# Attention in rounds of two items, on a hybrid decoder layer (one core)

## The chip, the cores and the metric

The kernel runs on one core of one Trainium2 chip. The metric is the device time of one execution in microseconds (us). The engines are TensorE (PE in the rows; PEld is its weight load), VectorE (DVE), ScalarE (ACT), GpSimd (POOL) and SyncE (SP). They run their own instruction streams and wait for each other by semaphores.

## The reference, cut to what matters

```python
x = x + 0.5 * swiglu(rmsnorm(x, norm_ffn1), ffn1_w_in, ffn1_w_out)
x = x + hybrid_mixer(rmsnorm(x, norm_mix), ...)
x = x + 0.5 * swiglu(rmsnorm(x, norm_ffn2), ffn2_w_in, ffn2_w_out)   # then the final RMSNorm
# hybrid_mixer: h @ w_in gives queries, keys, values and gates; then
y_nsa = g_c * softmax(q kc) vc + g_s * softmax(q ks) vs + g_w * softmax(q kw) vw   # 8 heads, 2 groups
y_dil = sum over 3 dilation groups of alpha * softmax(q_d k_d) v_d                 # 4 heads
merged = g_m0 * (y_nsa @ w_branch_nsa) + g_m1 * (y_dil @ w_branch_dil)
out = merged @ w_out
```

512 tokens, model width 1024, feed-forward width 2816, head width 64, everything float32.

## The kernel before

**Products.** Every large product (projections, feed-forward, merge) is made in three passes of split operands: each float32 operand is held as a rounded high part and a low part, and `three_pass` (L1362 to 1370) adds high by high, high by low and low by high into one PSUM bank. ScalarE makes the high part of each unit of weights (`act_split`, L698 to 709), VectorE the low part in two halves (`dve_split`, L956 to 966). Two slots of weights alternate; SyncE loads a unit when the split before it is done. The attention's own products are plain float32 on parts of the array: scores as tiles of 64x32 (`pe_scores`, L1553 to 1602), transposes of the probabilities on the full 128x128 array (`pe_transpose_probs`, L1604 to 1629), values as tiles of 128x64 (`pe_values`, L1640 to 1674). The rows show a float32 product on part of the array as two instructions.

**Items.** The attention runs over a list of 33 items. 24 are ("nsa", head, branch, query tiles): for each of four heads, query tiles (0, 1), (2,) and (3,), each for the two branches. One is ("cmp", 0), the compressed branch of all heads at once, at index 4. 8 are ("dil", pair, class). The number of probability blocks that are transposed is 6 for (0, 1) and (2,), and 8 for (3,), cmp and dil. Items alternate between two buffers of scores, of statistics and of probabilities. All values of a head (of a pair of dilated heads) add up in PSUM bank 6; `act_y` (L832 to 837) copies the bank to `y` when the head ends, and the first `pe_values` of the next head waits for `y_read`.

**One item on the engines.** `pe_scores` makes the scores; `dve_prepare` adds the mask and finds the row's top (L1151); `act_exp` takes the exponentials (L802 to 815); `dve_factor` forms the row's factor (reciprocal, gate) and scales the probabilities (L1191 to 1220); `pe_transpose_probs` transposes them into banks 4 and 5; `act_copy_probs` copies them to SBUF (L826, L830); `pe_values` multiplies by the values.

**Fills.** What is left of the projection (chunks 13 to 39) is spread between the items: FILL gives each item a part of one chunk, PIECES are halves or quarters of a chunk. A chunk of kind "n" (the dilated values, chunks up to 23) is 24 products of 256 columns, a chunk of kind "t" (queries, keys, merge gates, from 24) is 24 products of 512 columns. From chunk 13 on all use PSUM bank 7. A chunk's first product waits until VectorE has read the chunk before it (`dve_chunk`, L1102 to 1122, by `proj_read`).

**Order.** The order on each engine is written out by hand in `pe_attend`, `dve_attend` and `act_attend`. On TensorE, item n is: transpose n, scores n+2, values n-1, fill n. On VectorE: read the chunk that fill n-1 ended, factor n+1, prepare n+2, then a half of a weight split if SPLITS has one. On ScalarE: copy n, exponentials n+2, then the head's copy, then a weight split. GpSimd rotates queries and keys (RoPE) of each chunk that VectorE has read (`pool_rope`).

Of the kernel before, what the change touches and what calls it, by code (L numbers as in the profile page):

```python
# [34 lines left out]
P = 128  # L35
T = 512
# [6 lines left out]
DH = 64  # L43
# [58 lines left out]
def build(nc, x, positions, norm_ffn1, ffn1_w_in, ffn1_w_out, norm_mix, w_in, cmp_pos, cmp_w1, cmp_w2,  # L102
# [3 lines left out]
    with outer:  # L106
# [46 lines left out]
        with ExitStack() as scope:  # L153
# [4 lines left out]
            v_cmp = sb("v_cmp", [P, 2, DH], F32, scope)  # L158
# [87 lines left out]
        MIX0 = FU  # L246
# [101 lines left out]
        ITEMS = []  # L348
        for hh in range(HPG):
            ITEMS += [("nsa", hh, i, qts) for qts in ((0, 1), (2,), (3,)) for i in range(2)]  # L350
        ITEMS.insert(4, ("cmp", 0))
        N_NSA = len(ITEMS)
        LAST_OF = [ITEMS.index(("nsa", hh, 1, (TT - 1,))) for hh in range(HPG)]
        for hp in range(2):
# [12 lines left out]
        def ends_pair(n):  # L367

            if n < N_NSA:
                return LAST_OF.index(n) if n in LAST_OF else None  # L370
            return HPG + (n - N_NSA) // CLS if (n - N_NSA) % CLS == CLS - 1 else None
# [82 lines left out]

        PIECES = [piece for c in range(N_PRE, len(CH)) for piece in pieces_of(c)]
        N_QKV = sum(c < N_CH3 for c, _, _ in PIECES)
        QKV_STEPS, LAST_STEP = N_NSA, len(ITEMS) - 1
        FILL, done = {}, 0
        for n in range(-1, len(ITEMS)):
            if done == len(PIECES):  # L460
                break
            goal = (N_QKV * (n + 1) / QKV_STEPS if n < QKV_STEPS else
                    N_QKV + (len(PIECES) - N_QKV) * (n + 1 - QKV_STEPS) / (LAST_STEP - QKV_STEPS))
            count = 2 if n == -1 else min(4, max(1, round(goal - done)))
            took = [piece for piece in PIECES[done:done + count] if piece[0] == PIECES[done][0]]
            FILL[n] = (took[0][0], (took[0][1], took[-1][2]))
            done += len(took)

        def filled(n):

            c, part = FILL.get(n, (0, (0, 0)))
            return c if part[1] == KD else None
# [10 lines left out]
        for n in FILL:  # L483
            if filled(n) is not None and ends_unit(filled(n)):
                unit = CH[filled(n)][1] + 2
                wanted = min([m for m in FILL if CH[FILL[m][0]][1] == unit], default=n + 3)
                for half in range(2):
                    SPLITS.setdefault(n + 1 + half + (wanted > n + 3), []).append((unit, half))

        def by_class(name):  # L490

# [20 lines left out]
        def splits_y(n):  # L512

            return n - N_NSA - 2 if 0 <= n - N_NSA - 2 < 5 else None
# [305 lines left out]
        def act_copy_probs(act, n):  # L820
            it, pt = ITEMS[n], probs_t_of(n)
            act.wait_ge(trans_psum, n + 1)
            wait_probs_t_free(act, n)
            both = pt[:, 0:2 * T].rearrange("p (g k) -> p g k", g=2)
            if it[0] == "cmp":
                nc.scalar.activation(cmp_probs_t[:, :].rearrange("p (g k) -> p g k", g=2), ps[:, 4:6, :],  # L826
                                     ACT.Copy).then_inc(pt_act, 1)
            else:
                nk = width_of_item(it) if it[0] == "nsa" else T
                nc.scalar.activation(both[:, :, 0:nk], ps[:, 4:6, 0:nk], ACT.Copy).then_inc(pt_act, 1)  # L830

        def act_y(act, n):  # L832
            act.wait_ge(pv_psum, n + 1)
            src, dst = ps[:, 6, :], y[:, ends_pair(n), :]
            if n >= N_NSA:
                src, dst = src.rearrange("p (r i) -> p r i", r=CLS), dst.rearrange("p (i r) -> p r i", r=CLS)
            nc.scalar.activation(dst, src, ACT.Copy).then_inc(y_read, 1)
# [8 lines left out]
        def act_split_y(act, c):  # L846
            act.wait_ge(y_read, c + 1)
            act.wait_ge(scores_psum, N_NSA + CLS)
            nc.scalar.activation(y_parts[c][0][:, :], y[:, c, :], ACT.Copy).then_inc(y_hi_ready, 1)

        def act_attend(act, a, b):
            for n in range(a, b):
                act_copy_probs(act, n)
                if n + 2 < b:
                    act_exp(act, n + 2)
                if n > a and ends_pair(n - 1) is not None:
                    act_y(act, n - 1)
                c = filled(n - 1)
                if c is not None and ends_unit(c):
                    act_split(act, MIX0 + CH[c][1] + 2)  # L860
                if splits_y(n) is not None:
                    act_split_y(act, splits_y(n))
            act_y(act, b - 1)
            act_split_y(act, 5)

# [357 lines left out]
        def dve_split_y(dve, c):  # L1223
            dve.wait_ge(y_hi_ready, c + 1)
            V.tensor_tensor(y_parts[c][1][:, :], y[:, c, :], y_parts[c][0][:, :].bitcast(F32),
                            ALU.subtract).then_inc(y_lo_ready, 1)

        def dve_attend(dve, a, b):
            dve.wait_ge(gate_ready, 1)
            dve_factor(dve, a)  # L1230
            for n in range(a, b):
                c = filled(n - 1)
                if c is not None:
                    dve_chunk(dve, c)
                if n + 1 < b:
                    dve_factor(dve, n + 1)
                if n + 2 < b:
                    dve_prepare(dve, n + 2)

                for unit, half in SPLITS.get(n, ()):  # L1240
                    dve_split(dve, MIX0 + unit, half=half)
                if splits_y(n - 1) is not None:
                    dve_split_y(dve, splits_y(n - 1))
            for unit, half in SPLITS.get(b, ()):
                dve_split(dve, MIX0 + unit, half=half)

        def dve_final(dve):
            sums, var, std, inv, t = (last_stats[:, at:at + n] for at, n in ((0, 8), (8, 4), (12, 4), (16, 4), (20, 4)))
# [382 lines left out]

        def pe_cmp_values(hh, opens):
            rows = slice(hh * NC, hh * NC + NC)
            for at, w in ((0, T),) if opens else ((0, 3 * P), (3 * P, P)):
                for g in range(2):
                    last = mm(ps[g * DH:g * DH + DH, 6, at:at + w], v_cmp[rows, g, :],
                              cmp_probs_t[rows, g * T + at:g * T + at + w], start=opens, stop=False)
            return last

        def pe_values(pe, n):  # L1640
# [41 lines left out]

        def pe_attend(pe, a, b):
            pe_fill(pe, -1)
            for n in range(a, b):
                pe_transpose_probs(pe, n)
                if n + 2 < b:
                    pe_scores(pe, n + 2)
                late = n > a + 1 and ITEMS[n - 1][0] == "cmp"
                if n > a and not late:  # L1690
                    pe_values(pe, n - 1)
                if n in FILL:
                    pe_fill(pe, n)
                if late:
                    pe_values(pe, n - 1)

            pe.wait_ge(lo_ready, MIX0 + U_GM[2] + 1)
            pe.wait_ge(proj_read, len(CH))
            pe_merge_gate(pe, 2, 0)
            pe_values(pe, b - 1)  # L1700
            pe_merge_gate(pe, 2, 1)
# [132 lines left out]
```

## Time and profile before

| | |
|---|---|
| median of 3 runs | 1178.85 us (1176.39 to 1179.44) |
| profiled execution: time, span | 1176.46 us, 1174.7 us |
| busy share of the span | PE 99%, DVE 47%, ACT 33%, POOL 13% |
| granted TensorE clock | 0.999 |
| attention with its fills | 444.69 to 665.96 us of the span |

A row of the timeline has the start in us from the beginning of the span, the duration, the engine, the line of the kernel, the operation with its tiles (written<-read) and shapes, the count where equal instructions are merged, and in brackets how long the engine had been idle and who ended it. Products of TensorE overlap: from one start to the next is the time that one costs, and its own duration is longer. Starts have two decimals.

### The profile page before, as it was taken

The page shows a single profiled execution, that of the slowest core. Times are in us where ns is not written, and L with a number is a line of the kernel's source. Part 1 is how long each engine was busy: PE and PEld are TensorE (multiplying, and loading weights), DVE is VectorE, ACT ScalarE, POOL GpSimd, SP SyncE. Part 2 cuts the span into 40 slices and gives each one's busy share as a digit, 9 for nine tenths or more (in the row PEclk, how much of TensorE's full clock was granted, in tenths as well). Part 3 has the DMA queues.
Part 4 walks back from the last instruction along what each step waited for, and adds up shares of the span by engine and source line. Part 5 has one row for each costly group of instructions (what it writes and reads, how often), then busy time and mean ns, then how long its engine had stood idle before and what let it go on. Part 6 is the DMA issues. An engine that isn't in the chain of part 4 may idle for free.

```text
span 1174.7 us, 16419 instructions
## 1 busy us (share of the span) xinstructions
PE 1162.2 (99%) x6677; PEld 952.8 (81%) x6677; DVE 549.8 (47%) x834; ACT 391.8 (33%) x515; POOL 158.3 (13%) x190
## 2 busy tenths in 40 slices
PE   8999999999999999999999999999999999999997
PEld 6888888888888987777778888888888888888886
DVE  6444344363223467656664444653544444432123
ACT  6322323332223234443436422233523232321112
POOL 1000000000111472356661000021000000000000
PEclk9999999999999999999999999999999999999999
DMA  7332332323335931243231233333333333222221
GB/s 229 108 99 80 107 107 76 92 74 99 99 98 134 207 88 42 60 86 66 57 81 30 73 99 90 108 108 90 108 107 92 86 107 103 78 105 77 103 72 73
DMA packets 191716, 111.46 MB, mean 95 GB/s; under 512 B 31984, under 2 KB 184992, under 8 KB 191664
## 3 DMA queue, kind: packets, MB, share of 16 engines
q1 hardware_dynamic: 187104, 104.97, 32.9%
q0 software_dynamic: 4400, 5.61, 1.8%
q8 instruction: 38, 0.62, 0.2%
q10 hardware_dynamic: 160, 0.14, 0.0%
q14 instruction: 14, 0.11, 0.0%
HBM read 105.71 MB, written 2.10 MB: 92 GB/s over the span
## 4 chain that ended last, share of the span: by engine, by line
PE 96%; DVE 2%; ACT 1%; DMA 0%; issue 0%; SPq 0%; ACTq 0%; DVEq 0%
PE ps L1367 23%; PE ps L1368 22%; PE ps L1369 22%; PE ps L1504 3%; PE ps L1503 3%; PE ps L1505 3%; PE ps L1441 3%; PE ps L1442 3%; PE ps L1443 3%; PE ps L1580 2%; PE ps L1657 2%; PE ps L1628 2%; PE ps L1599 1%; DMA x_nat<-in_x 0%; PE ps L1623 0%; PE ps L1673 0%
## 5 line engine op out<-in xcount | busy, mean ns | idle before, releaser
L964 DVE TENSOR_TENSOR w_lo<-w_raw,w_hi 128x2048 fp32r<-128x2048 f32 (+5 forms) x111 | 224.9, 2026 | 395.5 <-ACT w_hi L709 395.3
L1367 PE MATMUL ps<-xg_hi,w_hi 128*128 128x512 f32 x992 | 389.5, 393 | 0.7 <-DVE xg_lo L1282 0.4
L1369 PE MATMUL ps<-xg_hi,w_lo 128*128 128x512 f32 x992 | 386.3, 389 | 0.0
L1368 PE MATMUL ps<-xg_lo,w_hi 128*128 128x512 f32 x992 | 386.2, 389 | 0.0
L709 ACT ACTIVATE w_hi<-w_raw 128x2048 fp32r<-128x2048 f32 (+3 forms) x99 | 179.4, 1812 | 351.4 <-PE ps L1369 209.9
L1367 PEld LDWEIGHTS ps<-xg_hi,w_hi 128*128 128x128 f32 x992 | 186.2, 188 | 41.9 <-issue 3.7
L1369 PEld LDWEIGHTS ps<-xg_hi,w_lo 128*128 128x128 f32 x992 | 186.2, 188 | 38.9
L1368 PEld LDWEIGHTS ps<-xg_lo,w_hi 128*128 128x128 f32 x992 | 186.3, 188 | 37.7
L751 ACT ACTIVATE tmp_a<-tmp_a 128x512 f32<-128x512 f32 x44 | 27.8, 632 | 124.2 <-DVE tmp_a L1026 124.2
L1441 PE MATMUL ps<-w_hi,p_hi 128*128 128x512 f32 x176 | 69.2, 393 | 0.0
L1443 PE MATMUL ps<-w_hi,p_lo 128*128 128x512 f32 x176 | 68.6, 390 | 0.0
L1442 PE MATMUL ps<-w_lo,p_hi 128*128 128x512 f32 x176 | 68.5, 389 | 0.0
L1503 PE MATMUL ps<-p_hi,w_hi 128*128 128x512 f32 x176 | 68.5, 389 | 0.0
L1504 PE MATMUL ps<-p_lo,w_hi 128*128 128x512 f32 x176 | 68.5, 389 | 0.0
L1505 PE MATMUL ps<-p_hi,w_lo 128*128 128x512 f32 x176 | 68.5, 389 | 0.0
L635 POOL COPY sumsq<-square 128x512 f32<-128x512 f32 x2 | 1.5, 750 | 410.3 <-ACT square L740 410.3
L830 ACT ACTIVATE probs_t<-ps 128x768 f32<-128x768 f32 (+1 forms) x32 | 29.4, 917 | 66.6 <-PE ps L1628 51.2
L1034 DVE TENSOR_TENSOR p_lo<-tmp_b,p_hi 128x512 f32 (+1 forms) x44 | 30.5, 692 | 38.3 <-ACT p_hi L753 38.3
L815 ACT ACTIVATE probs<-ps,stat 128x128 f32<-128x128 f32 (+2 forms) x64 | 33.0, 525 | 33.6 <-DVE stat L1151 33.6
L649 POOL DMA_DIRECT2D tmp_a<-pool x72 | 38.6, 543 | 41.5 <-DVE pool L1121 38.6
L1367 PE MATMUL ps<-slot,w_hi 128*128 128x512 f32 x112 | 43.7, 390 | 0.2 <-DVE xT L1350 0.2
L1369 PE MATMUL ps<-slot,w_lo 128*128 128x512 f32 x112 | 43.6, 389 | 0.0
(209 smaller groups left out, 1300.3 us busy)
## 6 DMA issues: line engine op xcount, KB each, us to landing
w_raw<-in_ffn_w_in SPq DMA_DIRECT2D x86, 512.0 KB, 5.1
w_raw<-in_w_in SPq DMA_DIRECT2D x32, 512.0 KB, 5.2
w_raw<-in_ffn_w_out SPq DMA_DIRECT2D x22, 512.0 KB, 4.4
w_raw<-in_ffn_w_out SPq DMA_DIRECT2D x16, 384.0 KB, 3.6
w_raw<-in_w_in SPq DMA_DIRECT2D x24, 256.0 KB, 4.4
w_raw<-in_ffn_w_out SPq DMA_DIRECT2D x16, 320.0 KB, 4.0
w_raw<-in_w_out SPq DMA_DIRECT2D x8, 512.0 KB, 4.1
x_nat<-in_x SPq DMA_DIRECT2D x8, 256.0 KB, 4.9
```

The costliest lines, as they stand in the source:

```text
L649: pl.dma_start(tmp_a[at + i:at + i + 8, :], x[at + j:at + j + 8, :]).then_inc(swap_landed, 16)
L709: nc.scalar.activation(w_hi[:, s, 0:w], w_raw[:, s, 0:w], ACT.Copy).then_inc(hi_ready, 1)
L964: lo = V.tensor_tensor(w_lo[:, s, c], w_raw[:, s, c], w_hi[:, s, c].bitcast(F32), ALU.subtract)
L1367: mm(out, ah, bh, start=(first and i == 0), stop=False)
L1368: mm(out, ah, bl, start=False, stop=False)
L1369: last = mm(out, al, bh, start=False, stop=(final and i == len(pairs) - 1))
L1441: mm(bank, ph, wh, start=False, stop=False)
L1442: mm(bank, ph, wl, start=False, stop=False)
L1443: last = mm(bank, pl, wh, start=False, stop=(ends and i == 1))
L1503: mm(bank, ah, p_hi[:, f, :], start=(f == 0), stop=False)
L1504: mm(bank, ah, p_lo[:, f, :], start=False, stop=False)
L1505: last = mm(bank, al, p_hi[:, f, :], start=False, stop=(f == FT - 1))
```

## The change

- `pe_attend` goes over two items at a time. For even n: transpose n, fill n, transpose n+1, scores n+2, scores n+3, values n, values n+1, fill n+1. Values of an item are made in its own round, where before they came one item later.
- `dve_attend`: factor n; read the chunk that fill n-1 ended; factor n+1; both halves of weight splits; read the chunk that fill n ended; prepare n+2 and n+3.
- `act_attend`: copy n; the weight split after fill n-1; copy n+1; the head's copy if item n ends a head; exponentials n+2 and n+3; the head's copy if item n+1 ends one; the weight split after fill n.
- The compressed item moves from index 4 to 5, so that the last item of every head and pair has an even index: 6, 12, 18, 24, 28 and 32.
- FILL: a whole chunk at each n below 24 except at 14 and 15, and 18 and 19; there, and from 24 on, one quarter at even n and three at odd n. From n = 10 the chunks are of kind "t". Each even n begins a new chunk.
- `pe_cmp_values` makes two products of 512 columns in all cases, where before the first head had four of 384 and 128 columns.

```diff
--- before.py
+++ after.py
@@ -348,7 +348,7 @@
         ITEMS = []
         for hh in range(HPG):
             ITEMS += [("nsa", hh, i, qts) for qts in ((0, 1), (2,), (3,)) for i in range(2)]
-        ITEMS.insert(4, ("cmp", 0))
+        ITEMS.insert(5, ("cmp", 0))
         N_NSA = len(ITEMS)
         LAST_OF = [ITEMS.index(("nsa", hh, 1, (TT - 1,))) for hh in range(HPG)]
         for hp in range(2):
@@ -454,14 +454,10 @@
 
         PIECES = [piece for c in range(N_PRE, len(CH)) for piece in pieces_of(c)]
         N_QKV = sum(c < N_CH3 for c, _, _ in PIECES)
-        QKV_STEPS, LAST_STEP = N_NSA, len(ITEMS) - 1
+        WHOLE = (10, 12, 16, 20, 22)
         FILL, done = {}, 0
-        for n in range(-1, len(ITEMS)):
-            if done == len(PIECES):
-                break
-            goal = (N_QKV * (n + 1) / QKV_STEPS if n < QKV_STEPS else
-                    N_QKV + (len(PIECES) - N_QKV) * (n + 1 - QKV_STEPS) / (LAST_STEP - QKV_STEPS))
-            count = 2 if n == -1 else min(4, max(1, round(goal - done)))
+        for n in range(-1, len(ITEMS) - 1):
+            count = 2 if n < 10 else 4 if n - n % 2 in WHOLE else (1, 3)[n % 2]
             took = [piece for piece in PIECES[done:done + count] if piece[0] == PIECES[done][0]]
             FILL[n] = (took[0][0], (took[0][1], took[-1][2]))
             done += len(took)
@@ -483,9 +479,8 @@
         for n in FILL:
             if filled(n) is not None and ends_unit(filled(n)):
                 unit = CH[filled(n)][1] + 2
-                wanted = min([m for m in FILL if CH[FILL[m][0]][1] == unit], default=n + 3)
                 for half in range(2):
-                    SPLITS.setdefault(n + 1 + half + (wanted > n + 3), []).append((unit, half))
+                    SPLITS.setdefault(n + 2 - n % 2 + half, []).append((unit, half))
 
         def by_class(name):
 
@@ -849,17 +844,27 @@
             nc.scalar.activation(y_parts[c][0][:, :], y[:, c, :], ACT.Copy).then_inc(y_hi_ready, 1)
 
         def act_attend(act, a, b):
-            for n in range(a, b):
-                act_copy_probs(act, n)
-                if n + 2 < b:
-                    act_exp(act, n + 2)
-                if n > a and ends_pair(n - 1) is not None:
-                    act_y(act, n - 1)
-                c = filled(n - 1)
+            def split_after(n):
+                c = filled(n)
                 if c is not None and ends_unit(c):
                     act_split(act, MIX0 + CH[c][1] + 2)
-                if splits_y(n) is not None:
-                    act_split_y(act, splits_y(n))
+
+            for n in range(a, b, 2):
+                act_copy_probs(act, n)
+                split_after(n - 1)
+                if n + 1 < b:
+                    act_copy_probs(act, n + 1)
+                if n < b - 1 and ends_pair(n) is not None:
+                    act_y(act, n)
+                for nn in (n + 2, n + 3):
+                    if nn < b:
+                        act_exp(act, nn)
+                if n + 1 < b - 1 and ends_pair(n + 1) is not None:
+                    act_y(act, n + 1)
+                split_after(n)
+                for nn in (n, n + 1):
+                    if splits_y(nn) is not None:
+                        act_split_y(act, splits_y(nn))
             act_y(act, b - 1)
             act_split_y(act, 5)
 
@@ -1227,22 +1232,22 @@
 
         def dve_attend(dve, a, b):
             dve.wait_ge(gate_ready, 1)
-            dve_factor(dve, a)
-            for n in range(a, b):
-                c = filled(n - 1)
-                if c is not None:
-                    dve_chunk(dve, c)
+            for n in range(a, b, 2):
+                dve_factor(dve, n)
+                if filled(n - 1) is not None:
+                    dve_chunk(dve, filled(n - 1))
                 if n + 1 < b:
                     dve_factor(dve, n + 1)
-                if n + 2 < b:
-                    dve_prepare(dve, n + 2)
-
-                for unit, half in SPLITS.get(n, ()):
-                    dve_split(dve, MIX0 + unit, half=half)
-                if splits_y(n - 1) is not None:
-                    dve_split_y(dve, splits_y(n - 1))
-            for unit, half in SPLITS.get(b, ()):
-                dve_split(dve, MIX0 + unit, half=half)
+                for nn in (n, n + 1):
+                    for unit, half in SPLITS.get(nn, ()):
+                        dve_split(dve, MIX0 + unit, half=half)
+                    if splits_y(nn - 2) is not None:
+                        dve_split_y(dve, splits_y(nn - 2))
+                if filled(n) is not None:
+                    dve_chunk(dve, filled(n))
+                for nn in (n + 2, n + 3):
+                    if nn < b:
+                        dve_prepare(dve, nn)
 
         def dve_final(dve):
             sums, var, std, inv, t = (last_stats[:, at:at + n] for at, n in ((0, 8), (8, 4), (12, 4), (16, 4), (20, 4)))
@@ -1631,10 +1636,9 @@
 
         def pe_cmp_values(hh, opens):
             rows = slice(hh * NC, hh * NC + NC)
-            for at, w in ((0, T),) if opens else ((0, 3 * P), (3 * P, P)):
-                for g in range(2):
-                    last = mm(ps[g * DH:g * DH + DH, 6, at:at + w], v_cmp[rows, g, :],
-                              cmp_probs_t[rows, g * T + at:g * T + at + w], start=opens, stop=False)
+            for g in range(2):
+                last = mm(ps[g * DH:g * DH + DH, 6, :], v_cmp[rows, g, :], cmp_probs_t[rows, g * T:g * T + T],
+                          start=opens, stop=False)
             return last
 
         def pe_values(pe, n):
@@ -1682,17 +1686,20 @@
 
         def pe_attend(pe, a, b):
             pe_fill(pe, -1)
-            for n in range(a, b):
+            for n in range(a, b, 2):
                 pe_transpose_probs(pe, n)
-                if n + 2 < b:
-                    pe_scores(pe, n + 2)
-                late = n > a + 1 and ITEMS[n - 1][0] == "cmp"
-                if n > a and not late:
-                    pe_values(pe, n - 1)
                 if n in FILL:
                     pe_fill(pe, n)
-                if late:
-                    pe_values(pe, n - 1)
+                if n + 1 < b:
+                    pe_transpose_probs(pe, n + 1)
+                for nn in (n + 2, n + 3):
+                    if nn < b:
+                        pe_scores(pe, nn)
+                for nn in (n, n + 1):
+                    if nn < b - 1:
+                        pe_values(pe, nn)
+                if n + 1 in FILL:
+                    pe_fill(pe, n + 1)
 
             pe.wait_ge(lo_ready, MIX0 + U_GM[2] + 1)
             pe.wait_ge(proj_read, len(CH))
```

## Rows read from the trace of the kernel before

**Rows 1.** The page, part 1: busy time, share of the span, instructions.

```profile
PE 1162.2 (99%) x6677; PEld 952.8 (81%) x6677; DVE 549.8 (47%) x834; ACT 391.8 (33%) x515; POOL 158.3 (13%) x190
```

**Rows 2.** Windows: 444.69 to 598.19; busy us (instructions) by engine, clock, DMA share.

```profile
444.69:598.19 153.50, 153.50 (x1455) 117.54 (x1456) 96.41 (x262) 67.22 (x147) 77.24 (x101) 1.00 0.32 67
```

**Rows 3.** Timeline, PE, one item: start, duration, engine line, tiles, count.

```profile
539.83 0.39 PE L1369 MATMUL ps<-xg_hi,w_lo 128*128 128x512 f32 x1
540.06 0.82 PE L1628 MATMUL ps<-const,probs 128*128 128x128 f32 x6
540.80 1.09 PE L1580 MATMUL ps<-pool 64*32 64x512 f32 x16
541.82 0.88 PE L1657 MATMUL ps<-probs_t,v_nsa 128*64 128x128 f32 x12
542.63 0.50 PE L1367 MATMUL ps<-xg_hi,w_hi 128*128 128x512 f32 x1
542.97 0.40 PE L1368 MATMUL ps<-xg_lo,w_hi 128*128 128x512 f32 x1
```

**Rows 4.** Timeline, PE, another item: the two halves of scores, values, fill.

```profile
484.12 0.55 PE L1580 MATMUL ps<-pool 64*32 64x384 f32 x8
...
484.46 0.53 PE L1580 MATMUL ps<-pool 64*32 64x384 f32 x8
...
484.92 1.09 PE L1657 MATMUL ps<-probs_t,v_nsa 128*64 128x128 f32 x16
485.95 0.39 PE L1367 MATMUL ps<-w_hi,xg_hi 128*128 128x256 f32 x1
```

**Rows 5.** Timeline, PE, second feed-forward block: transposes between full-array products.

```profile
1051.14 0.60 PE L1436 MATMUL ps<-const,xT 128*128 128x128 f32 x4
1051.49 0.48 PE L1441 MATMUL ps<-w_hi,p_hi 128*128 128x512 f32 x1
1051.81 0.40 PE L1442 MATMUL ps<-w_lo,p_hi 128*128 128x512 f32 x1
```

**Rows 6.** Timeline: last product of a fill, and its bank read.

```profile
514.27 0.39 PE L1369 MATMUL ps<-xg_hi,w_lo 128*128 128x512 f32 x1
...
514.69 0.69 DVE L1121 TENSOR_TENSOR pool<-ps,rstd_row 128x512 f32<-128x512 f32 x1 [0.22 <-PE ps L1369]
```

**Rows 7.** Timeline: a bank read ends and TensorE starts again.

```profile
650.88 0.69 DVE L1119 TENSOR_TENSOR square<-ps,rstd_row 128x512 f32<-128x512 f32 x1
...
651.71 0.47 PE L1367 MATMUL ps<-xg_hi,w_hi 128*128 128x512 f32 x1 [0.24 <-DVE square L1119]
```

**Rows 8.** Timeline, ACT: a head copied, then a weight split; the fifth-group copy.

```profile
487.70 0.59 ACT L837 ACTIVATE y<-ps 128x512 f32<-128x512 f32 x1
488.18 1.92 ACT L709 ACTIVATE w_hi<-w_raw 128x2048 fp32r<-128x2048 f32 x1
...
666.07 1.09 ACT L837 ACTIVATE y<-ps 128x512 f32<-128x512 f32 x1 [5.32 <-PE ps L1673]
```

**Rows 9.** Timeline, DVE: a 256-column read; first and last of the compressed factor.

```profile
460.56 0.48 DVE L1114 TENSOR_SCALAR v_dil<-ps,rstd_col 128x256 f32<-128x256 f32 x1 [1.16 <-PE ps L1369]
460.96 1.21 DVE L1191 TENSOR_REDUCE cmp_stat<-probs 128x32 f32<-128x1024 f32 x1
...
463.11 1.23 DVE L1201 TENSOR_TENSOR probs<-probs,cmp_stat 128x1024 f32<-128x1024 f32 x1
```

**Rows 10.** Groups by shape, 444 to 665: mask-and-top, exponential, scaling (384 columns).

```profile
L815 ACT ACTIVATE probs<-ps,stat 128x384 f32<-128x384 f32 x16 | 9.1, 577 | 11.2 <-DVE stat L1151 11.2
...
L1151 DVE CUSTOM_DVE_ANT_0 ps<-ps,mask 128x384 f32<-128x384 f32 x16 | 8.6, 577 | 0.1
...
L1213 DVE TENSOR_SCALAR probs<-probs,stat 128x384 f32<-128x384 f32 x16 | 6.0, 417 | 0.3
```

**Rows 11.** Timeline: a low part of weights beside a GpSimd product.

```profile
517.85 0.14 DVE L1151 DVE_READ_ACCUMULATOR2_ANT stat<- 128x1 f32 x1
517.91 1.30 POOL L650 TENSOR_TENSOR tmp_b<-pool,cos_t 128x512 f32<-128x512 f32 x1
```

## The prediction, made before the changed kernel ran

> **What bounds the kernel now.** I read the page's first part, then the windows of the attention, then single items in TensorE's timeline, then what stands beside them on VectorE and ScalarE. TensorE is busy 99% of the span [rows 1], so no other engine's saving counts unless TensorE waits for it. In the stretch of the first 24 items it is busy for 153.50 of 153.50 us, at full clock [rows 2]: there is no wait to remove. The change can win only where TensorE is busy with less than full use, and lose where it makes it wait. Such poor use is there: where the kind of product changes, the starts stand further apart than inside a kind.
>
> **What a crossing costs.** Inside a fill, products of 512 columns start 0.23 us apart, and so does the first transpose after a fill: fill to transposes costs nothing [rows 3]. A values block of 12 instructions takes 0.81 us [rows 3], one of 16 takes 1.03 [rows 4]: 4 more cost 0.22, a product (two instructions, 128 columns) 0.11, so six are worth 0.66 and 0.15 is the fixed cost of a block. Transposes have 128 columns too; six take 0.74 to the first score [rows 3] against 0.65: 0.09 for transposes to scores. Of two equal halves of scores the first lasts 0.34 and the one before the values 0.46 [rows 4]: 0.12. The first product of a fill after values lasts 0.34 instead of 0.23 [rows 3]: 0.11. Together 0.47 us per item. The order of the changed kernel has a crossing that the attention doesn't have before, transposes to fill. Its nearest rows are in the second feed-forward block: four transposes and the product behind them take 0.35 + 0.32 = 0.67 us, as 4 x 0.11 + 0.23 does: free [rows 5].
>
> The Trainium skill (TensorEngine Tiling (Array Packing), Key Properties) says that a change of the tiling mode, unlike a change of tile, drains TensorE. The rows agree [rows 3 to 5]: only changes between 128x128, 64x32 and 128x64 cost, each about a tenth of a us.
>
> **What the change saves.** A round of two items has each paid crossing once. Before, transposes meet scores at 30 items (scores 2 to 32, but for the compressed ones, whose first product is on the full array), after at 16: 14 x 0.09 = 1.3 us. Ends of scores blocks: 31 before, 17 after (one more inside the round with the compressed scores): 14 x 0.12 = 1.7. Values blocks: 32 before, 16 after: 16 x 0.15 = 2.4. Fills (and the first gate) behind scores or values: 33 before, 16 after, since those at even n follow transposes: 17 x 0.11 = 1.9. Sum 7.3 us. That scores join scores and values join values for nothing is not shown by any row, only that halves of one block do [rows 4]; if the waits between them break the join, the two middle terms fall away and 3.2 us is left. Above it the wait of 0.24 us that is there now before a fill [rows 7] may go. Bounds 3.2 to 7.6, taken 7.3, since each wait inserted there is for work that ended long before. The compressed values cost the same: the same columns in fewer products, on an array that streams columns; 0, bounds -0.2 to 0.
>
> **What it adds: the bank read between the factors.** Fill n now starts right behind transpose n, and waits until VectorE has read the bank that fill n-1 has just filled. Before, scores and values stood between. The read starts 0.42 us after the start of the last product and lasts 0.69 [rows 6]; TensorE starts again 0.14 after such a read ends (650.88 + 0.69 = 651.57 to 651.71) [rows 7]. So the fill can begin 1.25 us after that last product's start. Unhindered it would begin at 0.23 + 5 x 0.11 + 0.03 = 0.80 with six transposes, at 1.02 with eight (the 0.03 is the step from transpose to product in [rows 5]). The wait is 0.45 or 0.23. With 512 columns: n = 14, 16, 20, 22 have six, 12, 18, 24 to 30 and the gate behind 32 have eight: 4 x 0.45 + 7 x 0.23 = 3.4 us. With 256 columns the read is 0.48 [rows 9]; with a lag shorter by the half product, 0.11, and a step of 0.12 into the transposes: 0.31 + 0.48 + 0.14 - (0.12 + 0.55 + 0.03) = 0.23 for n = 2, 8, 10, none for eight transposes: 0.7 us. At n = 0 VectorE is the late one anyway. Sum 4.1. Bounds 2.5 (TensorE starts at the read's end, without the 0.14) to 6 (VectorE not free at once). In these places nothing is queued ahead of the read on VectorE but factor n, which transpose n has waited for.
>
> **The head's copy.** The last values of a head (n = 6, 12, 18, 24, 28) are now followed at once by values n+1, which open the next head in the same bank and wait for ScalarE's copy. Before, a transpose, scores and a fill of at least 1.4 us stood between. A copy is 0.59 us for a head and 1.09 for a pair of dilated heads [rows 8]. Before it stands the product's own length, estimated 0.3 from the lag of [rows 6] less the longer product; behind it 0.14 again [rows 7]; less 0.11 that the next product costs in any case: 0.93 x 4 + 1.43 = 5.2 us. Bounds 4.2 to 6. Behind the waiting copy on ScalarE are exponentials n+2 and n+3, so factor n+2 comes later. That is still hidden: from the end of scores n+2 to the copy's end it is about 0.8 + 1.0 + 0.9 = 2.7 us; exponentials (2 x 0.58), and scaling (2 x 0.42 and 0.35 of small steps) [rows 10] need 2.5 more, 5.2; TensorE has scores, two values blocks, the wait and a fill of 2.9 to 5.5, together 6.5 or more.
>
> **The chain to the next factor.** Scores n+2 to transposes n+2: mask and top 2 x 0.58, exponentials and scaling as above [rows 10], 3.7 us. Before, more than a whole item lay over it; now scores n+3, two values blocks and fill n+1, 0.8 + 1.6 + 2.9 = 5.3 at least. Hidden, if VectorE is free when the scores are done. It isn't in round 14: there fill 14 is a quarter (1.4 us), and both halves of a weight split stand ahead of prepare 16. ScalarE makes the high part (1.92 us [rows 8]) behind copy 14, about 3.6 us after transpose 14 starts. A half took 2.46 us where it met GpSimd's rotation, which runs in this stretch, against 2.46 - 1.30 = 1.16 worked out without [rows 11]. So prepare 16 starts at 6.0 to 8.0, its probabilities are ready at 9.7 to 11.7, and TensorE comes to transpose 16 at about 10.9 (two quarters' fill, two factors, four blocks, three quarters' fill): 0 to 0.8 us, taken 0.4. The compressed item's factor takes 3.4 us (460.96 to 464.34) [rows 9] behind a bank read of 0.5, over which lie eight transposes and a fill of 24 x 0.12: 3.8 against 4.1: 0.3, bounds 0 to 0.8.
>
> The Trainium skill (SBUF — State Buffer, SBUF: two separate sides) says that VectorE and GpSimd share a port pair under an exclusive lock, and the loser blocks for a whole instruction. The rows of that stretch agree [rows 11]. By it, each half split laid onto a rotation is late by up to 1.3 us; that is the third rival below.
>
> **Sum.** -7.3 + 4.1 + 5.2 + 0.4 + 0.3 = +2.7 us. The profiled execution took 1176.46 us (span 1174.7 and 1.8 around it), which gives 1179.2. It is the fast end of the runs shown, whose median is 1178.85; on that the same sum gives **1181.6 us**. DMA loads, merge and both feed-forward blocks stay as they are: each weight unit still has one whole unit of products between its release and its use.
>
> **Rivals.** (a) *Waits at their low bounds*: -7.6 + 2.5 + 4.2 = -0.9, 1178; with both smaller than any row, down to 1174. For it: the read's and copy's lags are from one or two rows. Against: the code makes both waits certain. (b) *The blocks don't join*: the pairs of scores and of values still pay 4.1 us, net +6.8, 1185.7. Against: [rows 4]. (c) *Late chains, the slower end by one mechanism*: VectorE reaches prepare n+2 late, because both halves of a split stand ahead of it and meet the rotation. It decides once the halves end more than 7 us after the round's first transpose; price up to 1.2 us in each of rounds 14, 18, 24 and 28, which begin with a quarter's fill, net 2.3 + 4.8 = +7, 1186. In all but round 14 I find at least 1 us of cover.
>
> **How the numbers follow.** Forecast 0.60 (1179 to 1184), (a) 0.16, (b) 0.09, (c) 0.15. A measurement of this kernel tells about 0.3%, 3.5 us, from no change: 1175.3 and 1182.4 are the bounds. Of the forecast's 0.60 about 0.35 lies under 1182.4; of (a) 0.09 is under 1175.3. So faster 0.09, same 0.42, slower 0.49. The range for 8 in 10 goes from the middle of (a) to the ends of (b) and (c): 1177 to 1187.
>
> **What would show it.** In the changed trace: starts of scores n+3 and values n+1 without the extra tenth; fills at even n that begin 0.2 to 0.5 us late with VectorE's read as releaser, 14 times; five gaps of 0.9 to 1.4 us on TensorE that end with ScalarE's copy; at most two gaps that end with a scaling. It would be wrong if TensorE's busy sum in the attention doesn't fall by some 7 us, or if gaps by scalings add up to more than 2 us.

## The result

| | before | changed |
|---|---|---|
| median of 20 runs each | 1176.81 us | 1179.68 us |
| ratio changed to before | | 1.0026 (1.0017 to 1.0034) |
| profiled execution: span | 1174.7 us | 1176.2 us |

The changed kernel is slower by 0.26%, 3.1 us (2.0 to 4.0). The forecast was +2.7 us. It was laid on a median of three runs, 1178.85; twenty runs of the same kernel have 1176.81, which is why the 1181.6 stands 1.9 us above the time measured. Runs in which TensorE was granted a lower clock are longer: the kernel before took 1175.1 to 1177.2 us in its runs at 0.999 and 1178.4 to 1180.6 at 0.995. It has 0.999 in 12 of its 41 runs beside the experiments, the changed kernel in none of its 20. So a few tenths of the 3.1 us may be the clock (an estimate from these runs); nothing here separates them.

The page's first part and chain, changed kernel:

```profile
PE 1159.1 (99%) x6673; PEld 954.4 (81%) x6673; DVE 552.4 (47%) x834; ACT 391.6 (33%) x515; POOL 162.2 (14%) x190
...
PE 96%; DVE 2%; ACT 1%; issue 0%; DMA 0%; SPq 0%; ACTq 0%; DVEq 0%
```

TensorE is busy for 3.1 us less than in [rows 1], and the span is 1.5 us longer. So its idle time grows by more than its busy time falls. The windows from the first transposes to the last values, before and then changed (start:end, length, then busy time and instructions of PE, PEld, DVE, ACT, POOL, clock, DMA share, GB/s):

```profile
444.69:664.93 220.24, 220.00 (x2286) 172.47 (x2287) 134.29 (x339) 98.88 (x199) 91.76 (x116) 1.00 0.28 61
```

```profile
443.63:666.51 222.88, 217.02 (x2283) 173.97 (x2283) 137.64 (x339) 98.61 (x199) 96.55 (x117) 1.00 0.27 60
```

The attention is 2.64 us longer (222.88 - 220.24). The other 1.1 us by which the spans differ from that lie in front of it: the first transposes waited 1.25 us for VectorE's scaling in the profiled execution before, 0.34 in the changed one. The instructions up to there are the same in both kernels, so I don't count this wait to the change. That it has no part in it is not shown: the three traces with the item-by-item order have 1.25, 1.29 and 0.48, the seven with rounds 0.20 to 0.43.

The waits of TensorE, longest in total first (engine, tile and line that waited, whom for; us, times, longest), changed kernel. L1415 is of the start of the kernel; the others are new, or, L1633, now at another place:

```profile
PE ps L1640 <- ACT y L832: 2.4, 3, 0.8
PE ps L1415 <- DMA x_nat<-in_x: 1.6, 1, 1.6
...
PE ps L1677 <- ACT y L832: 1.3, 1, 1.3
PE ps L1633 <- DVE probs L1218: 1.0, 2, 0.7
PE ps L1677 <- issue: 0.7, 1, 0.7
PE ps L1372 <- DVE pool L1126: 0.7, 3, 0.2
```

L1640 and L1677 are the values that open a head, and `y` at L832 is the head's copy: 2.4 + 1.3 + 0.7 us idle at five places (the one put down to "issue" is the opening of the dilated items behind the fourth head's copy). L1372 is a fill, and `pool` at L1126 the bank read. Such idle time is counted from the modelled end of the product before, so it understates: where 0.22 is shown, the start is 0.46 late, as the next rows show.

Three places in the timeline of the changed kernel (start, duration, engine, line, tiles, count, and idle time in brackets). First the pairs of scores and of values in a round that ends no head:

```profile
497.03 1.73 PE L1585 MATMUL ps<-pool 64*32 64x384 f32 x32
498.70 1.53 PE L1661 MATMUL ps<-probs_t,v_nsa 128*64 128x128 f32 x24
500.16 0.39 PE L1372 MATMUL ps<-w_hi,xg_hi 128*128 128x256 f32 x1
```

Two values blocks of 12 take 1.46 us (498.70 to 500.16), against 2 x 0.81 apart [rows 3]: one fixed cost of 0.15 is gone. Then a head's end:

```profile
485.83 1.09 PE L1661 MATMUL ps<-probs_t,v_nsa 128*64 128x128 f32 x16
487.72 1.07 PE L1640 MATMUL ps<-square,v_cmp 32*64 32x512 f32 x4 [0.79 <-ACT y L832]
488.72 0.88 PE L1661 MATMUL ps<-probs_t,v_nsa 128*64 128x128 f32 x12
```

```profile
486.98 0.60 ACT L832 ACTIVATE y<-ps 128x512 f32<-128x512 f32 x1 [1.68 <-PE ps L1661]
```

16 values instructions hold the place for 1.89 (485.83 to 487.72), because the next head waits for the copy that runs from 486.98 to 487.58, and starts 0.14 after it. The same step where nothing is waited for, one round earlier:

```profile
474.85 1.09 PE L1661 MATMUL ps<-probs_t,v_nsa 128*64 128x128 f32 x16
475.87 1.07 PE L1640 MATMUL ps<-square,v_cmp 32*64 32x512 f32 x4
```

There it is 1.02 us, so the wait costs 0.87.

Last a fill behind six transposes, in round 14:

```profile
537.30 0.39 PE L1374 MATMUL ps<-xg_hi,w_lo 128*128 128x512 f32 x1
537.53 0.82 PE L1633 MATMUL ps<-const,probs 128*128 128x128 f32 x6
538.57 0.47 PE L1372 MATMUL ps<-xg_hi,w_hi 128*128 128x512 f32 x1 [0.22 <-DVE pool L1126]
```

```profile
537.73 0.69 DVE L1126 TENSOR_TENSOR pool<-ps,rstd_row 128x512 f32<-128x512 f32 x1 [3.76 <-PE ps L1374]
```

From the last product's start to the fill's are 1.27 us, where 0.80 would do: 0.43 to the read, 0.69 of read, 0.15 to the restart (0.42 and 0.14 in [rows 6, 7]).

### The profile page after: what moved, and what is told of

Same layout as the page of the kernel before. It is cut to its first block, busy times and chain, and to the rows that moved or that the text cites. A ratio compares the mean times of both kernels' runs of the same rounds, so it can differ in the third digit from the quotient of the medians.

```text
span 1176.2 us, 16411 instructions
## 1 busy us (share of the span) xinstructions
PE 1159.1 (99%) x6673; PEld 954.4 (81%) x6673; DVE 552.4 (47%) x834; ACT 391.6 (33%) x515; POOL 162.2 (14%) x190
## 4 chain that ended last, share of the span: by engine, by line
PE 96%; DVE 2%; ACT 1%; issue 0%; DMA 0%; SPq 0%; ACTq 0%; DVEq 0%
PE ps L1372 23%; PE ps L1374 22%; PE ps L1373 22%; PE ps L1509 3%; PE ps L1508 3%; PE ps L1510 3%; PE ps L1448 3%; PE ps L1446 3%; PE ps L1447 3%; PE ps L1661 2%; PE ps L1585 2%; PE ps L1633 1%; PE ps L1604 1%; PE ps L1677 1%; PE ps L1628 1%
## 5 line engine op out<-in xcount | busy, mean ns | idle before, releaser
L1372 PE MATMUL ps<-xg_hi,w_hi 128*128 128x512 f32 x992 | 389.3, 392 | 1.1 <-DVE pool L1126 0.7
L1372 PEld LDWEIGHTS ps<-xg_hi,w_hi 128*128 128x128 f32 x992 | 186.2, 188 | 42.9 <-issue 5.0
L1372 PE MATMUL ps<-slot,w_hi 128*128 128x512 f32 x112 | 43.7, 390 | 0.2 <-DVE xT L1355 0.2
L1373 PE MATMUL ps<-slot,w_hi 128*128 128x512 f32 x112 | 43.6, 389 | 0.0
```

The source lines that it names most:

```text
L1372: mm(out, ah, bh, start=(first and i == 0), stop=False)
L1373: mm(out, ah, bl, start=False, stop=False)
```

## The experiments

Each was run beside the kernel before on the same chip.

**A fill between the last values of a head and the first of the next.** From the changed kernel:

```diff
-                for nn in (n, n + 1):
+                split = ends_pair(n) is not None
+                for nn in (n,) if split else (n, n + 1):
                     if nn < b - 1:
                         pe_values(pe, nn)
                 if n + 1 in FILL:
                     pe_fill(pe, n + 1)
+                if split and n + 1 < b - 1:
+                    pe_values(pe, n + 1)
```

> The changed kernel, but in the five rounds whose first item ends a head, fill n+1 stands between values n and values n+1. Theory (the sum of the prediction): the head's copy then lies behind a fill of 2.9 to 5.5 us. The five gaps in front of the next head's values go (4 x 0.95 and 1.45 = 5.2 us saved); the values block is cut in two (0.15) and meets transposes (about 0.06), 5 x 0.2 = 1.0 us paid; and in the five rounds that follow, values n+1 now also cover the read of the bank (0.23, 0.45, 0.45, 0.24, 0.24 = 1.6 us saved). Net 5.8 us less than the changed kernel, so 2.7 less than the kernel before: ratio to before 0.9977. Rival (the copy only holds up ScalarE, and the exponentials behind it then come late anyway): the gaps move to the scalings of item n+2, and the ratio stays at 1.002 to 1.003.

Measured: 1173.42 us, ratio 0.9974 (0.9963 to 0.9984). The waits of TensorE in this kernel no longer have a line with `y`; this is what is left of the attention's:

```profile
PE ps L1633 <- DVE probs L1218: 0.6, 2, 0.4
...
PE ps L1372 <- DVE pool L1126: 0.2, 1, 0.2
```

The attention lasts 217.04 us (443.08 to 660.12), 5.8 less than in the changed kernel, as expected. So the copies did stand on the path, and nothing took their place. One edit of the order turns the change from 0.26% slower into 0.26% faster than the kernel before.

**The same in all 16 rounds** (`split = True`).

> The changed kernel, but in all 16 rounds fill n+1 stands between values n and values n+1. Theory: as in the first experiment the copies are hidden (5.2 us), and now every bank read between the factors is covered by values n+1 as well (4.1 us), for 16 more crossings of 0.2 us (3.4): net 5.9 less than the changed kernel, ratio to before 0.9977, within 0.0008 of the first experiment; no gap on TensorE ends with a bank read in the attention. Rival (a crossing costs nothing, the gain of the rounds is elsewhere): the 3.4 us are not paid, net 9.3 less, ratio 0.995.

Measured: 1174.45 us, ratio 0.9981 (0.9973 to 0.9990). No wait for a bank read is left in the attention. The rival, free crossings, would have given 0.995, outside the interval. The attention is 4.4 us shorter than in the changed kernel (443.95 to 662.40), where 5.9 was expected: the extra crossings cost more than the 0.2 us taken. Timeline of this kernel, fill, values, transposes, fill:

```profile
562.68 0.39 PE L1374 MATMUL ps<-xg_hi,w_lo 128*128 128x512 f32 x1
563.00 1.09 PE L1661 MATMUL ps<-probs_t,v_nsa 128*64 128x128 f32 x16
564.02 1.09 PE L1633 MATMUL ps<-const,probs 128*128 128x128 f32 x8
564.87 0.48 PE L1372 MATMUL ps<-xg_hi,w_hi 128*128 128x512 f32 x1
```

The fill's last product lasts 0.32 to the values' start instead of 0.23: fill to values costs 0.09, which I had left out. Eight transposes last 0.85 to the fill, where 7 x 0.11 + 0.03 = 0.80 would be unhindered: values to transposes cost about 0.05. With the 0.15 of the block it is about 0.3 a round, so 16 rounds pay some 4.7 us and not 3.4. A gap of 0.7 us in front of transposes 26 is new here too.

**The blocks taken apart.** In the ten rounds that end no head:

```diff
+                if ends_pair(n) is None and n + 3 < b:
+                    for nn in (n, n + 1):
+                        pe_scores(pe, nn + 2)
+                        pe_values(pe, nn)
```

> The changed kernel, but in the ten rounds that end no head (and have two scores to make) the order is scores n+2, values n, scores n+3, values n+1: same work, and blocks of a kind no longer meet. Theory: each round pays one more end of scores (0.12) and one more fixed cost of a values block (0.15), 2.7 us in all: ratio to the kernel before 1.0049, and no new idle time on TensorE. Rival (the blocks cost the same wherever they stand, the mode is no matter): 0, ratio 1.0026.

Measured: 1182.94 us, ratio 1.0054 (1.0041 to 1.0067). The same scores and values as in the timeline above, in this kernel:

```profile
497.82 0.88 PE L1585 MATMUL ps<-pool 64*32 64x384 f32 x16
498.63 0.88 PE L1661 MATMUL ps<-probs_t,v_nsa 128*64 128x128 f32 x12
499.43 1.09 PE L1585 MATMUL ps<-pool 64*32 64x512 f32 x16
500.45 0.88 PE L1661 MATMUL ps<-probs_t,v_nsa 128*64 128x128 f32 x12
501.26 0.39 PE L1372 MATMUL ps<-w_hi,xg_hi 128*128 128x256 f32 x1
```

3.44 us (497.82 to 501.26) against 3.13 joined (497.03 to 500.16): 0.31 in this round. Summed from the starts of all blocks of the attention, scores take 1.24 us more than in the changed kernel and values 1.35: 2.6 in ten rounds, 0.26 a round, where 0.27 was expected. The ratios differ by 0.0028, 3.3 us. No new idle time stands beside it. What the rounds save is the crossings.

**The bank read made twice.** From the changed kernel, in front of the read between the factors:

```diff
+                    dve.wait_ge(proj_psum, filled(n - 1) + 1)
+                    w = T if CH[filled(n - 1)][0] == "t" else 256
+                    V.tensor_tensor(sumsq[:, 0:w], ps[:, bank_of(filled(n - 1)), 0:w], rstd_row[:, 0:w], ALU.mult)
                     dve_chunk(dve, filled(n - 1))
```

> The changed kernel, but VectorE makes the bank read between the factors twice (first into a tile that nothing reads). Theory (fill n waits for this read in every round from 12 on and in those with six transposes before): 0.61 us more in 11 rounds with 512 columns, about 0.4 us more in 6 with 256 columns (in three the transposes leave no margin, in three 0.05 to 0.1): 6.7 + 2.3 = 9 us more, ratio to the kernel before 1.010; the waits in front of the fills at even n are 1.07 (six transposes) and 0.85 us (eight). Rival (the read lies beside the transposes and the wait seen there has another source): under 1 us more, ratio 1.003.

Measured: 1187.74 us, ratio 1.0095 (1.0081 to 1.0108), 8 us above the changed kernel, where 9 were expected. Timeline around fill 16:

```profile
585.02 0.81 PE L1636 MATMUL ps<-const,probs 128*128 128x128 f32 x6
585.22 0.69 DVE L1240 TENSOR_TENSOR sumsq<-ps,rstd_row 128x512 f32<-128x512 f32 x1 [2.56 <-PE ps L1377]
585.83 0.68 DVE L1126 TENSOR_TENSOR pool<-ps,rstd_row 128x512 f32<-128x512 f32 x1
...
586.66 0.47 PE L1375 MATMUL ps<-xg_hi,w_hi 128*128 128x512 f32 x1 [0.82 <-DVE pool L1126]
```

Idle 0.82 instead of 0.22: the whole step of 0.6 us from one read to the next goes onto the path. The read sets the start of the fill.

**One half of a weight split a round later.** From the changed kernel:

```diff
-                    SPLITS.setdefault(n + 2 - n % 2 + half, []).append((unit, half))
+                    at = n + 2 - n % 2 + half
+                    SPLITS.setdefault(at + (at in (15,)), []).append((unit, half))
```

> The changed kernel, but the second half of the weight split of round 14 stands in round 16. Theory (both halves ahead of prepare 16, each 2.2 us long beside GpSimd's rotation, make the probabilities of item 16 late): prepare 16 starts 2.2 us earlier, and the wait of 0.67 us in front of transposes 16 goes to 0; the time falls by about 0.7 us, too little to tell by ratio (1.0020), so the trace decides. Rival (transposes 16 wait for another reason, the exponentials or the copy): the wait stays between 0.4 and 0.8 us.

The trace decides. Changed kernel, VectorE and then TensorE:

```profile
541.02 4.39 DVE L969 TENSOR_TENSOR w_lo<-w_raw,w_hi 128x1024 fp32r<-128x1024 f32 x2 [1.55 <-ACT w_hi L704]
545.34 0.55 DVE L1156 CUSTOM_DVE_ANT_0 ps<-ps,mask 128x384 f32<-128x384 f32 x1
...
548.16 0.75 DVE L1218 TENSOR_SCALAR probs<-probs,stat 128x384 f32<-128x384 f32 x2
```

```profile
548.97 0.44 PE L1633 MATMUL ps<-const,probs 128*128 128x128 f32 x2 [0.67 <-DVE probs L1218]
```

With the half moved, VectorE and TensorE:

```profile
543.28 0.55 DVE L1157 CUSTOM_DVE_ANT_0 ps<-ps,mask 128x384 f32<-128x384 f32 x1
...
546.10 0.75 DVE L1219 TENSOR_SCALAR probs<-probs,stat 128x384 f32<-128x384 f32 x2
```

```profile
548.30 0.82 PE L1634 MATMUL ps<-const,probs 128*128 128x128 f32 x6
549.33 0.47 PE L1373 MATMUL ps<-xg_hi,w_hi 128*128 128x512 f32 x1 [0.22 <-DVE pool L1127]
```

Prepare 16 comes 2.1 us earlier, the probabilities are ready well before transposes 16, and that wait is gone. In its place stands the bank read's 0.22, which the late transposes had covered. Measured: 1178.73 us, ratio 1.0021 (1.0008 to 1.0034), which can't be told from the changed kernel's.

**Both waits covered.** The first experiment's edit with `or n in (14, 20)` in its condition, and the half moved in rounds 14 and 24.

> The changed kernel with three edits: fill n+1 between values n and n+1 in the five rounds that end a head and in rounds 14 and 20; the second half of the weight split of round 14 in round 16, and that of round 24 in round 26. Theory: against the first experiment the bank reads behind rounds 14 and 20 (0.45 each) are covered for 0.3 each, 0.3 us saved, and the wait in front of transposes 16 (0.45 there) goes: 0.75 us less than the first experiment, ratio to the kernel before 0.9968 (0.9974 - 0.0006). Rival (the split halves then delay factor 18 or 28): 0.9974 or more, with a new wait in front of those transposes.

Measured: 1172.97 us, ratio 0.9968 (0.9955 to 0.9980). In the attention TensorE is idle in two places, 0.34 us before the first transposes and 0.10 before those of the compressed item. This is the lowest median of the study, but against the first experiment the intervals overlap. By the traces the attention is even 0.8 us longer than there (443.50 to 661.36, 217.86), because TensorE, with no idle time in front, was granted less clock for some 4 us right behind the compressed scores, most of it at 1.2 instead of 2.4 GHz. Window in this kernel; the clock is the third number from the end:

```profile
463.50:466.00 2.50, 2.50 (x27) 2.17 (x25) 2.32 (x3) 0.00 (x0) 0.00 (x0) 0.56 1.25 212
```

The values and the fill that begin there take 5.99 us (463.50 to 469.49) against 4.45 at full clock in the first experiment (463.07 to 467.52). Without these 1.5 us the attention would be 0.7 shorter than there, where 0.75 was expected. So the two small edits are shown by the waits that are gone, not by the time.

**The fill behind the transposes alone, in the kernel before.**

```diff
                 pe_transpose_probs(pe, n)
+                if n in FILL:
+                    pe_fill(pe, n)
                 if n + 2 < b:
                     pe_scores(pe, n + 2)
-                late = n > a + 1 and ITEMS[n - 1][0] == "cmp"
-                if n > a and not late:
-                    pe_values(pe, n - 1)
-                if n in FILL:
-                    pe_fill(pe, n)
-                if late:
+                if n > a:
                     pe_values(pe, n - 1)
```

> The kernel before, item by item, with one part of the change alone: fill n stands directly behind transpose n, ahead of scores n+2 and values n-1. Theory: the crossing from transposes to a fill is free, but fill to scores, scores to values, values to transposes cost 0.09 + 0.12 + 0.15 + 0.06 = 0.42 us an item (the first and the last from the two experiments before), so only 0.05 x 31 = 1.5 us is saved; and each fill that begins a chunk now waits for the bank read: with 512 columns seven behind six transposes (0.45) and eight behind eight (0.24), with 256 columns six of 0.23, 6.5 us. Net +5.0: ratio to the kernel before 1.0043. Rival (what costs in the changed kernel are the rounds and their backlog on VectorE, not the place of the fill): ratio 0.999.

Measured: 1238.24 us, ratio 1.0518 (1.0502 to 1.0533). Neither theory gave that. Timeline around a fill of 512 columns behind eight transposes, VectorE, then TensorE:

```profile
524.70 0.30 DVE L1151 CUSTOM_DVE_ANT_0 ps<-ps,mask 128x128 f32<-128x128 f32 x1 [4.27 <-PE ps L1580]
...
529.66 1.22 DVE L964 TENSOR_TENSOR w_lo<-w_raw,w_hi 128x1024 fp32r<-128x1024 f32 x1 [3.58 <-ACT w_hi L709]
530.80 0.68 DVE L1121 TENSOR_TENSOR pool<-ps,rstd_row 128x512 f32<-128x512 f32 x1
```

```profile
525.33 1.09 PE L1628 MATMUL ps<-const,probs 128*128 128x128 f32 x8
531.63 0.76 PE L1367 MATMUL ps<-xg_hi,w_hi 128*128 128x512 f32 x1 [5.21 <-DVE pool L1121]
```

The read itself is as short as ever. It is queued behind prepare, which waits for scores that now come after the fill, and behind a half split, which waits for ScalarE's high part, itself behind the exponentials that wait for prepare.

These waits are some 42 us of the 62 by which the span is longer. Another 17 us are busy time: TensorE is busy for 1179.6 us against 1162.2, more than half of it at a lower granted clock. The window over the fill of 24 products that follows the wait shown (clock third from the end):

```profile
531.63:539.80 8.17, 8.17 (x24) 6.22 (x24) 1.15 (x5) 0.00 (x0) 6.07 (x7) 0.67 0.05 8
```

Its first twelve products start 0.43 us apart, at 1.2 GHz, and the rest 0.23, at 2.4. The next such fill, behind 1.47 us of waiting, takes 5.65 us at full clock. The four fills behind waits of 3.7 to 5.2 us take 8.17, 7.23, 8.56 and 8.50, 9.9 us more together than four of 5.65. So the long waits are paid here a second time, in the work behind them.

I had asked who reads the bank and for how long, and not what stands ahead of the read on VectorE.

**The read moved ahead of prepare**, added to the last one (its expectation calls that the fifth experiment):

```diff
-                c = filled(n - 1)
-                if c is not None:
-                    dve_chunk(dve, c)
+                if n == a and filled(-1) is not None:
+                    dve_chunk(dve, filled(-1))
                 if n + 1 < b:
                     dve_factor(dve, n + 1)
+                c = filled(n)
+                if c is not None:
+                    dve_chunk(dve, c)
```

> The fifth experiment (the kernel before with fill n directly behind transpose n) took 5.2% more where 0.4% was expected. Its trace shows 43 us of waits in front of fills that end with the bank read. Theory: the read of chunk n-1 is queued on VectorE behind prepare n+1 and the weight split, and prepare n+1 waits for scores n+1, which now come only after fill n-1; so the read is up to 5 us late. Here one edit is added: VectorE reads the chunk that fill n ended behind factor n+1 and ahead of prepare n+2. The read then lies beside scores n+2, values n-1 and transposes n+1 (2.2 us or more), so the waits in front of fills go, those of 0.23 to 0.45 us too, and what stays is the saving of 0.05 us an item: ratio to the kernel before 0.9987, between 0.997 and 1.001. Rival (the scores come too late after the fill for the factors, whoever reads the bank): the waits move to the scalings in front of transposes, ratio above 1.02.

Measured: 1191.05 us, ratio 1.0109 (1.0088 to 1.0130), against 1.0518. Waits of TensorE:

```profile
PE ps L1369 <- DVE w_lo L964: 8.0, 5, 2.3
PE ps L1625 <- DVE probs L1220: 2.8, 1, 2.8
```

The waits for bank reads are gone, some 42 us, so the queue was their cause; with them went most of the slower products (busy 1167.0 us, granted clock 0.994 against 0.985). The time did not come down to 0.9987: now the low part of the next unit of weights is late at five places, and the last item's scaling. The theory was right on the read and wrong that nothing was late behind it.

## Why the prediction was right, point by point

Measured terms are from the starts in the changed kernel's timeline, each taken against the same step without a wait.

| term | predicted us | measured us |
|---|---|---|
| crossings saved | -7.3 | -7.3 (what is left when the waits are taken from 2.64) |
| bank reads in front of fills | +4.1 | +4.0, at 16 places |
| head's copies | +5.2 | +5.2, at 5 places (5.0 by the step of 1.02) |
| transposes 16 | +0.4 | +0.8 |
| compressed item's factor | +0.3 | +0.25 |
| the wait of [rows 7] gone | 0 | -0.3 |
| sum, attention | +2.7 | +2.6 |

- **What bounds it.** TensorE alone; right: every term of the table is a wait or a step on TensorE.
- **The sign of being wrong.** The prediction would be wrong "if TensorE's busy sum in the attention doesn't fall by some 7 us". It fell by 3.0 (220.00 to 217.02). The sign was badly chosen: busy time runs to the modelled end of a product, so of the 10.0 us of waits found by the starts only 5.9 are shown as idle, and the other 4.1 stand in the busy sum. Taken out, busy time fell by 7.1.
- **Crossings.** Right in size, though the -7.3 is a remainder and not a count. The scores blocks, which wait for nothing, can be counted: 33.5 us before, 31.5 changed. The third experiment, at 0.26 a round against 0.27 worked out, shows that joining is the gain. Rival (b), blocks that don't join, is refuted by the joined blocks of 1.46 us. That transposes to fill is free holds: where no read was late, the fill started 0.03 to 0.09 after the last transpose.
- **Bank reads.** 1.27 us from the last product to the fill, where 1.25 was worked out. The doubled read shows the cause, the waits of the second experiment that it can be covered. The sum had one of them too many: at n = 16 it counted 0.45 for the read and 0.4 for late transposes, but late transposes cover the read; small waits of 0.03 to 0.11 us in other places, taken as nothing, made up for most of it.
- **Head's copy.** Each 0.95 for a head, 1.42 for the pair of dilated heads, where 0.93 and 1.43 were worked out. That counts the next product at the 0.11 it costs inside a block; three of the heads open with values of another tiling, and there the step without a wait is 1.02, which makes it 0.87, 5.0 in all, and the crossings -7.1. That the exponentials behind the copy stay hidden was right: with the copies covered in the first experiment, no scaling came to stand in their place.
- **Transposes 16.** The mechanism was right and the size low: the two halves took 4.39 us together, near the upper end (2 x 2.46), so the probabilities were late by 0.8, the bound, and not 0.4. The row of the prediction's 2.46 us, in the kernel before, is this one:

```profile
517.85 2.46 DVE L964 TENSOR_TENSOR w_lo<-w_raw,w_hi 128x1024 fp32r<-128x1024 f32 x1
```

- **Rival (c)**, late chains in rounds 14, 18, 24 and 28: only round 14, as the cover worked out said.
- **Waits left out.** The 0.24 us wait of [rows 7] went, as its sentence allowed, but the sum had not taken it.
- **Luck.** That the sum is right to 0.1 us is in part luck: 0.4 too little for transposes 16 stands against the 0.3 us wait left out. The terms are right to some 0.4 us each.
- **The chances.** The change lies 0.4 us inside the bound of 3.5 that I had set between "same" and "slower"; twenty runs resolve 0.26% as slower. The 0.49 for "slower" hung in part on the three runs' median, from which the forecast was laid.

What stays open: why the first transposes wait 0.2 to 1.3 us from one execution to the next. VectorE's scaling there runs beside GpSimd's rotation, but no run moved one of them.

## What to carry to other kernels

Where one engine is always busy, look at the distance of starts where the kind of its work changes: joining like work saved some 7 us here with 4 instructions fewer of 6677. Joining also takes the cover off what stood between: list for each pair of steps that become neighbours what the second one waits for, and keep one unrelated piece of work between them just there, as the first experiment does. When a step is moved earlier on one engine, ask of each engine that serves it what is queued ahead of the service; in the kernel with the fill behind the transposes alone, a read of 0.68 us kept TensorE waiting for up to 5.2 us by what was queued ahead of it, and the products behind the longest waits were slower too.

## What the runs showed of the hardware

A change of the array's tiling costs TensorE about a tenth of a us each way: fill to values 0.09, transposes to scores 0.09, values to fill 0.11, scores to values 0.12, values to transposes about 0.05; between transposes and split products, both on the full array, nothing. The Trainium skill (TensorEngine Tiling (Array Packing), Key Properties) says that changing the mode drains TensorE and changing the tile doesn't; the rows read here agree with that, with these sizes. What I had not expected is that both sides pay beside GpSimd: two halves of a split of 1.22 us each took 4.39, and GpSimd's own products in that stretch took longer too, here in the changed kernel:

```profile
540.82 1.29 POOL L645 TENSOR_TENSOR tmp_b<-pool,cos_t 128x512 f32<-128x512 f32 x1
542.23 2.10 POOL L647 TENSOR_TENSOR tmp_a<-tmp_a,sin_t 128x512 f32<-128x512 f32 x1
544.48 2.10 POOL L654 TENSOR_TENSOR pool<-tmp_a,tmp_b 128x512 f32<-128x512 f32 x1
```
